# Input loads with semaphores of their own, and a position-bias transfer moved from ScalarE's DMA queue to SyncE's

## The chip, the cores and the metric

The kernel runs on one core of a Trainium2 chip. The core has five engines that run side by side and meet at semaphores: TensorE (PE in the profile; its weight loads are PEld), VectorE (DVE), ScalarE (ACT), GpSimd (POOL) and SyncE (SP). Transfers between DRAM and the on-chip memory run on 16 DMA engines. They are issued from the instruction streams of SP, ACT and POOL; in the profile the queue of SP is q1 and the queue of ACT is q10. The metric is the device time of one execution in microseconds (us), of which less is better.

## The reference, cut to what matters

The reference is a forward pass over 256 tokens of 1024 features in float32: a first block (short convolution and differential attention side by side, cross attention, and a product-key layer that gathers 128 expert rows per token), and a second block of two layers with an MLP each. Only the start of the first block bears on the change:

```python
h = rmsnorm(x, norm_mix_g[l])
proj = h @ w_in[l]
cb, cc, cx, q, k, v, gc, ga = jnp.split(proj, split_points, axis=-1)
...
rel = qpos[:, None] - kpos[None, :]
bias = jnp.transpose(rel_bias[t5_bucket(rel)], (2, 0, 1)).astype(jnp.float32)
logits = jnp.einsum('bqhcd,bkhcd->bhcqk', qi, k).astype(jnp.float32) * scale
logits = logits + bias[None, :, None]
```

The bias of a query and a key depends only on their distance and the head. It is therefore a Toeplitz matrix per head, of 256 x 256 numbers made from one row of 512 numbers. All inputs are in DRAM at the start; the output is written back at the end.

## The kernel before, in words

Every product with a weight matrix is cut into 154 halves of a chunk, each 1024 rows by 256 columns of weights, 1 MB. `load(n)` (L436, issued at L437 by SP) brings half n into `raw`, which has three slots. ScalarE rounds it into `w_hi` (L498, `high_parts`), VectorE makes the rest `w_lo` (L1235, `low_parts`), and TensorE does three products of 16 matmuls each for a half (L886, `half_chunk`): hi by hi, lo by hi, hi by lo. SP waits before `load(n)`, n of 3 or more, until `w_lo` of half n-3 is made (semaphore `lo_ready`), so a load can be issued about two halves before TensorE wants it.

The order in which halves are multiplied is written out by hand: q, k, v, cx and so on, four halves each. Every engine has its instructions in a fixed order, and a wait holds up all that stands behind it on that engine. Results of products go to four PSUM banks in turn (`LIN`), everything else to the other four (`MISC`); `plan()` numbers both.

The start. SP loads x (L440, one DMA of 1 MB) and half 0, then waits for `const_in` (48, that is all three constants) before halves 1 and 2. ACT issues the constants: `consts` with the identity matrix (L483), `vecs` with the gains (L484), `bc` with the lambda vectors, copied to all 128 partitions (L485); then the two inputs of the bias, `rel_sb` (L486) and `onehot` (L487). TensorE waits for the three constants and for x, then turns x (16 transposes, L918) and spreads the inverse roots (L927). VectorE waits for the three constants, does four small operations on `bc` (L1466, L1467), waits for x, and then does `take_norm` (L1253, L1261, the copy L1267, and L1274). Its `w_lo` of half 0 stands between L1261 and L1267. ScalarE waits for x, sums the squares (L511), makes `w_hi` of half 0, and rounds the normed rows (L559).

The bias. After the first two halves of q TensorE computes the row of 512 biases of each of the 8 heads with one float32 matmul (L1010) into a MISC bank, and VectorE copies it to `bias_row` (L1473), which lies on 8 partitions. ScalarE, after its four copies of q, issues the DMA at L643, which writes `bias_row` to DRAM (`scratch`) 128 times per head, each row of 512 numbers 513 numbers after the one before: 1024 rows of 2 KB, 2 MB in all. After four copies of k, ScalarE waits for that write (`bias_out`) and issues two reads (L649) of 1 MB each, which take 256 numbers at a pitch of 512 and so get the Toeplitz matrices of both query blocks. Behind this wait on ScalarE stand the rounding of the next weights and the copies of v. The biases are used by VectorE from the first scores on (L1358), after half 16.

Of the kernel before, what the change touches and what calls it, by code (L numbers as in the profile page):

```python
# [16 lines left out]
P = 128  # L17
D = 1024
S = 256
# [25 lines left out]
AHEAD = 2  # L45
EARLY_SLOTS = 5
EXP_AT = 12


SWA_ORDER = [h for j in range(SWA_TILES) for h in (6 * (j // 3) + j % 3, 6 * (j // 3) + 3 + j % 3)]  # L50
# [36 lines left out]
def plan():  # L87

    lin, last, misc = {}, {}, {}
    half = 0
    seen = {}
    for n, c in enumerate(CHUNKS):

        for norm_ in ROOTED:
            if FIRST_CHUNK[norm_] == n:
                lin["roots", norm_] = len(lin)  # L100
        i = seen.get(c, 0)
        seen[c] = i + 1
        for j in range(2):
            half += 1
            key = (c, 2 * (i % 2) + j) if c.startswith("down") else (c, 2 * i + j)
            lin.setdefault(key, len(lin))
            last[key] = half

    def m(*name):
        misc[name] = len(misc)  # L110

    def norm(n):
        for j in range(4):
            m("xT", n, j)

    def attention(kind, items, group, lag):
        for i in range(min(lag, items)):
            for g in range(group):
                m("S", kind, i * group + g)
        for i in range(items):  # L120
            if i + lag < items:
                for g in range(group):
                    m("S", kind, (i + lag) * group + g)
            if i:
                m("O", kind, i - 1)
            m("T", kind, i)
        m("O", kind, items - 1)

    norm("mix")
    m("bias")  # L130
    attention("diff", HEADS, 2, 1)
    norm("mem")
    for j in range(4):
        m("sub", j)
    norm("mem2")
    for l in "ab":
        m("mkr", l)
    norm("cross")
    attention("cross", CROSS_HEADS, 1, 2)
    norm("ffn")  # L140
    for tb in range(TB):
        for j in range(4):
            m("sc", tb, j)
    norm("mixa")
    for g in range(2):
        for j in range(3):
            m("pool", g, j)
        if g == 0:
            m("mqr", "a")
    attention("mema", MEM_HEADS, 1, 2)  # L150
    norm("mlpa")
    norm("mixb")
    m("kr")
    for j in range(4):
        m("qr", j)
    attention("swa", SWA_HEADS, 1, 2)
    attention("memb", MEM_HEADS, 1, 2)
    norm("mlpb")
    return lin, last, misc


def build(nc, x_in, mem_in, mem2_in, wstream, experts, vecs_in, bc_in, final_g, rel_in, keys_in, pool_in,
# [3 lines left out]
    with ctx:  # L166
# [5 lines left out]
        def sem(name):  # L172
            sems[name] = ctx.enter_context(nc.semaphore(name))
            return sems[name]
# [127 lines left out]
        lin_free = [sem(f"lin_free{i}") for i in range(4)]  # L302
        misc_full = sem("misc_full")
        misc_free = [sem(f"misc_free{i}") for i in range(4)]
        x_in_s = sem("x_in_s")
        mem_in_s = sem("mem_in_s")
        mem2_in_s = sem("mem2_in_s")
        const_in = sem("const_in")
        row_in = sem("row_in")
        bias_out = sem("bias_out")  # L310
        bias_in = sem("bias_in")
# [51 lines left out]
        def misc_bank(key):  # L363
            return banks[4 + MISC[key] % 4]
# [4 lines left out]
        def wait_misc(eng, key):  # L369
            eng.wait_ge(misc_full, MISC[key] + 1)  # L370
# [4 lines left out]
        def empty_misc(ins, key):  # L375
            ins.then_inc(misc_free[MISC[key] % 4], 1)
# [4 lines left out]
        def misc_emptied(eng, key):  # L381
            eng.wait_ge(misc_free[MISC[key] % 4], MISC[key] // 4 + 1)
# [51 lines left out]
        @block.sync  # L434
        def _(sp):
            def load(n):  # L436
                sp.dma_start(raw[:, n % RAW, :, :], wstream[n].rearrange("p (a b) -> p a b", a=KC))\  # L437
                  .then_inc(raw_in[n % RAW], 16)

            sp.dma_start(x[:, :, :], x_in.rearrange("(t p) d -> p t d", p=P)).then_inc(x_in_s, 16)  # L440
            load(0)

            sp.wait_ge(const_in, 48)
            for n in range(1, NHALF):

                if n >= RAW:
                    sp.wait_ge(lo_ready, n + 1 - RAW)
                load(n)

            for j in range(4):  # L450
                lin_emptied(sp, ("downb", j))
            sp.dma_start(out.rearrange("(t p) d -> p t d", p=P), x[:, :, :]).then_inc(out_s, 16)
            sp.wait_ge(out_s, 16)
# [26 lines left out]

        @block.scalar
        def _(act):
            act.dma_start(consts[:, :], consts_in[:, 0:3 * P + TOPK]).then_inc(const_in, 16)  # L483
            act.dma_start(vecs[:, :], vecs_in).then_inc(const_in, 16)  # L484
            act.dma_start(bc[:, :], bass.AP(bc_in.tensor, 0, [[0, P], [1, NBC]])).then_inc(const_in, 16)  # L485
            act.dma_start(rel_sb, rel_in).then_inc(row_in, 16)  # L486
            act.dma_start(onehot, onehot_in).then_inc(row_in, 16)  # L487

            halves = [0]

            def high_parts(upto):

                for n in range(halves[0], min(upto, NHALF)):
                    act.wait_ge(raw_in[n % RAW], 16 * (n // RAW + 1))

                    if n >= HI:
                        act.wait_ge(half_done, n - HI + 1)
                    act.activation(w_hi[:, n % HI, :, :], raw[:, n % RAW, :, :], ACT.Copy).then_inc(hi_ready, 1)  # L498
                halves[0] = max(halves[0], upto)
# [6 lines left out]
            def sum_squares(n, src, row_ready=None):  # L506

                for tb in range(TB):
                    if row_ready:
                        row_ready(tb)  # L510
                    act.activation(xn[:, tb, :] if src is x else junk[:, 4 * tb:4 * tb + 4, :],  # L511
                                   src[:, tb, :] if src is x else src[:, tb, :].rearrange("p (a b) -> p a b", a=4),
                                   ACT.Square, accum_out=stats(n)[1][:, tb:tb + 1]).then_inc(squares, 1)
# [41 lines left out]
            def high_rows(n, buf, k=0):  # L555

                for j in range(4):
                    act.wait_ge(norm_rows, 2 * (norm_pairs(n, k) + j + 1))
                    act.activation(op_hi[:, buf, 2 * j:2 * j + 2, :], norm_t[:, 2 * j:2 * j + 2, :], ACT.Copy)\  # L559
                       .then_inc(norm_hi, 1)  # L560
# [62 lines left out]
                empty_lin(e, key)  # L623


            act.wait_ge(x_in_s, 16)
            sum_squares("mix", x)
            high_parts(1)
            high_rows("mix", 0)

            point(act, "zeros")
            for j in range(4):
# [5 lines left out]
                empty_lin(e, ("q", j))  # L638


            misc_emptied(act, ("bias",))
            head = P * (2 * S + 1)
            act.dma_start(bass.AP(scratch.tensor, 0, [[head, HEADS], [2 * S + 1, P], [1, 2 * S]]),  # L643
                          bias_row.unsqueeze(1).broadcast_to([HEADS, P, 2 * S])).then_inc(bias_out, 16)
            for j in range(4):
                copy_lin(("k", j), k_diff[:, 2 * j:2 * j + 2, :])
            act.wait_ge(bias_out, 16)
            for qb in range(TB):
                act.dma_start(bias[:, :, qb, :], bass.AP(scratch.tensor, S - 1 - P * qb,  # L649
                                                         [[2 * S, P], [head, HEADS], [1, S]])).then_inc(bias_in, 16)  # L650
            for j in range(4):
                copy_lin(("v", j), v_diff[:, :, j * HW:(j + 1) * HW])
            for j in range(4):
# [184 lines left out]
        def _(pe):  # L838
# [70 lines left out]

                return dict(hi_made=made(split_hi), lo_made=made(split_lo))  # L910

            def turn_rows(n, j, src=x):

                b = fill_misc(("xT", n, j))
                for f in range(2):
                    for tb in range(TB):
                        at = (2 * j + f) * P
                        mm = pe.transpose(b[:, f * S + tb * P:f * S + (tb + 1) * P], src[:, tb, at:at + P], ident)  # L918
                mm.then_inc(misc_full, 1)
# [8 lines left out]
                                   start=True, stop=True)  # L928
                mm.then_inc(roots_full, 1)

            def norm(n, src=x):
                for j in range(4):
                    turn_rows(n, j, src)
                spread_roots(n)

            def product_and_norm(src, weight, n, **k):
# [64 lines left out]
                    mm.then_inc(misc_full, 1)  # L1001
                o(items - 1)

            pe.wait_ge(const_in, 48)
            pe.wait_ge(x_in_s, 16)
            norm("mix")
            features(0, **normed("mix"))
            pe.wait_ge(row_in, 32)
            b = fill_misc(("bias",))
            pe.matmul(b[0:8, :], rel_sb, onehot, start=True, stop=True).then_inc(misc_full, 1)  # L1010
            for _ in range(3):
                features(0)
            for _ in range(2):
# [199 lines left out]
        def _(dve):  # L1213
# [246 lines left out]
            do(dve.memset(small[:, 8:9], 1e-5))  # L1460
            at_point(dve.memset(small[:, 9:10], 1e-6), "zeros")

            dve.wait_ge(const_in, 48)
            for j in range(2):
                at = 2 * j * HD
                do(dve.tensor_tensor(bc[:, at:at + HD], bc[:, at:at + HD], bc[:, at + HD:at + 2 * HD], ALU.mult))  # L1466
                dve.tensor_reduce(small[:, j:j + 1], bc[:, at:at + HD], AX.X, ALU.add).then_inc(lam_sums, 1)  # L1467
            dve.wait_ge(x_in_s, 16)
            take_norm("mix", [("mix", 0)], 1)
            low_parts(4)  # L1470

            wait_misc(dve, ("bias",))
            empty_misc(dve.tensor_copy(bias_row, misc_bank(("bias",))[0:8, :]), ("bias",))  # L1473
            low_parts(LAST[("cx", 3)] + 1)
            dve.wait_ge(lam_exps, 1)

# [435 lines left out]
```

## Time and profile before

| | us |
|---|---|
| median of 3 runs | 1864.82 |
| the 3 runs | 1862.05, 1864.82, 1865.51 |
| the profiled execution | 1864.95 |
| its span | 1863.1 |
| mean granted clock of TensorE | 0.962 |

The span is the time from the first to the last recorded instruction; the profiled execution's own time is 1.85 us longer. TensorE is busy for 84% of the span, VectorE for 62%, ScalarE for 40%. The chain of waits is followed back from the last instruction, at each step to what released it, so that its shares say what the end of the kernel waited for. Times inside the kernel are counted from the start of the span.

### The profile page before, as it was taken

The numbers are of one execution on the slowest core, as the hardware profiler recorded it, in microseconds if no ns is written. First come the engines' busy times: TensorE is split into PE (matmuls) and PEld (weight loads), VectorE is DVE, ScalarE is ACT, GpSimd is POOL, SyncE is SP. The second block draws the span as 40 slices with busy tenths as digits, with TensorE's granted clock in tenths as the row PEclk, the third lists the DMA queues.
The fourth block names the chain that finished last, engine by engine and source line by source line (L and its number), as shares of the span: only waits on it lengthen the run. The fifth ranks groups of instructions, "written<-read, shape, count | busy, mean of one in ns | idle before, by whom it ended". The sixth has DMA issues, their size and how long they took to land.

```text
span 1863.1 us, 23407 instructions
## 1 busy us (share of the span) xinstructions
PE 1565.1 (84%) x9254; PEld 1227.5 (66%) x9254; DVE 1149.9 (62%) x2012; ACT 739.4 (40%) x1373; POOL 248.2 (13%) x271
## 2 busy tenths in 40 slices
PE   7798989799898777777877777766999989789998
PEld 6698978699786222322323222246899988589998
DVE  5249777864556667666666766448544558754453
ACT  4143564424433343333334333233455335345532
POOL 0000000000002333333333333300000000000000
PEclk9999989899999999999999999988999999899999
DMA  5663335154248999999999999932255543015552
GB/s 214 158 227 136 140 132 181 69 182 157 91 158 323 422 421 422 422 421 421 421 422 413 423 421 414 420 124 90 101 186 185 186 159 131 12 68 181 184 186 106
DMA packets 64589, 443.84 MB, mean 238 GB/s; under 512 B 6975, under 2 KB 9279, under 8 KB 11872
## 3 DMA queue, kind: packets, MB, share of 16 engines
q0 software_dynamic: 36864, 268.45, 34.8%
q1 hardware_dynamic: 22720, 163.59, 24.4%
q10 hardware_dynamic: 4896, 10.31, 2.1%
q8 instruction: 73, 1.20, 0.3%
q14 instruction: 36, 0.29, 0.0%
HBM read 439.17 MB, written 3.15 MB: 237 GB/s over the span
## 4 chain that ended last, share of the span: by engine, by line
PE 52%; DMA 25%; DVE 14%; ACT 5%; issue 3%; ACTq 0%; POOL 0%; DVEq 0%
PE banks L886 40%; DMA arena<-experts,xn 22%; PE banks L1110 7%; DVE w_lo L1235 3%; DMA scratch<-arena 3%; DVE arena L1650 2%; PE banks L977 1%; PE banks L964 1%; DVE arena L1516 1%; ACT xn L758 1%; PE banks L918 1%; DVE arena L1794 1%; ACT xn L762 1%; ACT w_hi L498 1%; DVE xn L1274 1%
## 5 line engine op out<-in xcount | busy, mean ns | idle before, releaser
L1110 PE MATMUL banks<-arena,xn 128*128 128x512 f32 x1024 | 478.5, 612 | 156.8 <-ACT xn L762 153.7
L1235 DVE TENSOR_TENSOR w_lo<-raw,w_hi 128x2048 fp32r<-128x2048 f32 x154 | 352.2, 2290 | 265.2 <-PE banks L886 204.5
L1110 PEld LDWEIGHTS banks<-arena,xn 128*128 128x128 f32 x1024 | 187.0, 192 | 448.0 <-ACT xn L762 253.2
L1650 DVE CUSTOM_DVE_ANT_0 arena<-arena,banks 128x1024 f32<-128x1024 f32 x256 | 312.3, 1220 | 212.4 <-DMA arena<-experts,xn 209.4
L498 ACT ACTIVATE w_hi<-raw 128x2048 fp32r<-128x2048 f32 x154 | 293.6, 1909 | 175.2 <-PE banks L886 135.6
L473 POOL DMA_INDIRECT arena<-experts,xn x256 | 240.9, 941 | 451.9 <-PE banks L1110 383.4
L886 PE MATMUL banks<-op_hi,w_hi 128*128 128x256 f32 x1520 | 228.2, 291 | 16.7 <-ACT op_hi L559 11.2
L886 PE MATMUL banks<-op_hi,w_lo 128*128 128x256 f32 x1520 | 219.9, 289 | 19.7 <-DVE w_lo L1235 19.7
L886 PEld LDWEIGHTS banks<-op_hi,w_hi 128*128 128x128 f32 x1520 | 202.7, 196 | 26.1 <-issue 17.4
L886 PE MATMUL banks<-op_lo,w_hi 128*128 128x256 f32 x1520 | 217.7, 287 | 0.0
L886 PEld LDWEIGHTS banks<-op_hi,w_lo 128*128 128x128 f32 x1520 | 201.3, 197 | 22.0 <-DVE w_lo L1235 22.0
L886 PEld LDWEIGHTS banks<-op_lo,w_hi 128*128 128x128 f32 x1520 | 200.7, 196 | 0.0
L751 ACT ACTIVATE xn<-xn,stat 128x2 f32<-128x2 f32 x128 | 38.0, 297 | 401.7 <-DVE xn L1650 401.7
L886 PE MATMUL banks<-w_hi,op_hi 128*128 128x256 f32 x944 | 135.6, 287 | 21.6 <-ACT w_hi L498 17.3
L886 PEld LDWEIGHTS banks<-w_hi,op_hi 128*128 128x128 f32 x944 | 123.4, 195 | 23.3 <-issue 23.3
L464 POOL TENSOR_TENSOR stat<-stat,small 128x2 f32<-128x2 f32 x10 | 7.0, 695 | 976.9 <-DVE stat L1253 976.9
L886 PE MATMUL banks<-w_lo,op_hi 128*128 128x256 f32 x944 | 134.9, 286 | 1.2 <-DVE w_lo L1235 1.2
L886 PE MATMUL banks<-w_hi,op_lo 128*128 128x256 f32 x944 | 134.3, 286 | 0.0
L886 PEld LDWEIGHTS banks<-w_lo,op_hi 128*128 128x128 f32 x944 | 123.6, 195 | 1.9 <-DVE w_lo L1235 1.7
L886 PEld LDWEIGHTS banks<-w_hi,op_lo 128*128 128x128 f32 x944 | 123.7, 195 | 0.0
L762 ACT ACTIVATE xn<-consts,xn 128x128 f32<-128x128 f32 x256 | 89.0, 395 | 4.2
L758 ACT ACTIVATE xn<-xn 128x1 f32<-128x1 f32 x256 | 61.6, 288 | 4.2
(206 smaller groups left out, 1173.4 us busy)
## 6 DMA issues: line engine op xcount, KB each, us to landing
raw<-wstream SPq DMA_DIRECT2D x154, 1024.0 KB, 4.8
arena<-experts,xn POOLq DMA_INDIRECT x256, 13.3
scratch<-arena ACTq DMA_DIRECT2D x1, 2048.0 KB
arena<-scratch ACTq DMA_DIRECT2D x2, 1024.0 KB, 9.9
xn<-mem_in ACTq DMA_DIRECT2D x2, 1024.0 KB, 4.9
x<-x_in SPq DMA_DIRECT2D x1, 1024.0 KB, 5.8
arena<-keys_in ACTq DMA_DIRECT2D x1, 1024.0 KB, 4.9
out_dram<-x SPq DMA_DIRECT2D x1, 1024.0 KB, 4.0
```

The costliest lines, as they stand in the source:

```text
L473: pool.indirect_dma_start(rows[:, k % GSLOTS, :], None, experts, bass.IndirectOffsetOnAxis(ap=expert[:, k // PAIRS, at:at + 1], axis=0))\
L498: act.activation(w_hi[:, n % HI, :, :], raw[:, n % RAW, :, :], ACT.Copy).then_inc(hi_ready, 1)
L751: act.activation(gact[:, s:s + 2], dots[:, s:s + 2], ACT.Gelu, scale=stats("ffn")[3][:, k // PAIRS:k // PAIRS + 1]).then_inc(gelu_ready, 1)
L758: act.activation(wact[:, s + e:s + e + 1], gact[:, s + e:s + e + 1], ACT.Copy, scale=weight[:, k // PAIRS, at:at + 1]).then_inc(wact_ready, 1)
L762: act.activation(diag[:, s + e, :], ident, ACT.Copy, scale=wact[:, s + e:s + e + 1])\
L886: mm = pe.matmul(lin_bank(key)[:, tokens_], l, m, start=start, stop=stop, skip_group_check=not (first and last))
L918: mm = pe.transpose(b[:, f * S + tb * P:f * S + (tb + 1) * P], src[:, tb, at:at + P], ident)
L964: mm = pe.matmul(b[:, qb * S:qb * S + seen], l, r[:, 0:seen], start=(n == 0), stop=(n == len(pairs) - 1))
L977: mm = pe.matmul(b[:, e * S + q0:(e + 1) * S], part_(kb), prob_t[:, (ITEM0[kind] + i) % 2, kb * S:(kb + 1) * S - q0], start=(kb == 0), sto ...
L1110: mm = pe.matmul(sums[:, n, :], diag[:, s, :], rows[:, s, D + n * CW:D + (n + 1) * CW], start=False, stop=False, skip_group_check=True)
L1235: dve.tensor_tensor(w_lo[:, n % LO, :, :], raw[:, n % RAW, :, :], w_hi[:, n % HI, :, :].bitcast(F32), ALU.subtract).then_inc(lo_ready, 1)
L1650: dve.tensor_tensor_reduce(u, u, token_rows[k // PAIRS][:, :, :], 1.0, 0.0, ALU.mult, ALU.add, dots[:, s:s + 1]).then_inc(dot_ready, 1)
```

## The change

Three things are edited.

1. x is loaded by two DMAs, one for each block of 128 tokens, with a semaphore each; each constant has its own semaphore. TensorE waits for the identity alone, and for a block of x before its first transpose of it; VectorE for the identity and the gains; ScalarE for a block of x before its squares. VectorE's four operations on `bc` stand behind `low_parts(4)`, and the load of `bc` behind `rel_sb` and `onehot` on ACT. SP waits for the identity and the gains before half 1.
2. The matmul of the bias stands between the 16 transposes and the spreading of the roots, in a LIN bank. ScalarE, instead of VectorE, copies it to `bias_row`, after `w_hi` of half 0.
3. The write to DRAM and the two reads are issued by SP: the write ahead of the wait of `load(5)`, and, ahead of the wait of `load(8)`, the wait for the write and the two reads.

```diff
+BIAS_WRITE_AT = 5
+BIAS_READ_AT = 8
...
+        if n == 0:
+            lin["bias",] = len(lin)
...
     norm("mix")
-    m("bias")
...
-            sp.dma_start(x[:, :, :], x_in.rearrange("(t p) d -> p t d", p=P)).then_inc(x_in_s, 16)
+            for tb in range(TB):
+                sp.dma_start(x[:, tb, :], x_in[tb * P:(tb + 1) * P, :]).then_inc(x_in_s[tb], 16)
             load(0)
 
-            sp.wait_ge(const_in, 48)
+            sp.wait_ge(ident_in, 16)
+            sp.wait_ge(vecs_in_s, 16)
+            head = P * (2 * S + 1)
             for n in range(1, NHALF):
 
+                if n == BIAS_WRITE_AT:
+                    lin_emptied(sp, ("bias",))
+                    sp.dma_start(bass.AP(scratch.tensor, 0, [[head, HEADS], [2 * S + 1, P], [1, 2 * S]]),
+                                 bias_row.unsqueeze(1).broadcast_to([HEADS, P, 2 * S])).then_inc(bias_out, 16)
+                if n == BIAS_READ_AT:
+                    sp.wait_ge(bias_out, 16)
+                    for qb in range(TB):
+                        sp.dma_start(bias[:, :, qb, :],
+                                     bass.AP(scratch.tensor, S - 1 - P * qb,
+                                             [[2 * S, P], [head, HEADS], [1, S]])).then_inc(bias_in, 16)
                 if n >= RAW:
                     sp.wait_ge(lo_ready, n + 1 - RAW)
                 load(n)
...
             act.dma_start(rel_sb, rel_in).then_inc(row_in, 16)
             act.dma_start(onehot, onehot_in).then_inc(row_in, 16)
+            act.dma_start(bc[:, :], bass.AP(bc_in.tensor, 0, [[0, P], [1, NBC]])).then_inc(bc_in_s, 16)
...
-            act.wait_ge(x_in_s, 16)
-            sum_squares("mix", x)
+            sum_squares("mix", x, lambda tb: act.wait_ge(x_in_s[tb], 16))
             high_parts(1)
+            act.wait_ge(bias_rows, 1)
+            empty_lin(act.activation(bias_row, lin_bank(("bias",))[0:8, :], ACT.Copy), ("bias",))
             high_rows("mix", 0)
...
-            misc_emptied(act, ("bias",))
-            head = P * (2 * S + 1)
-            act.dma_start(bass.AP(scratch.tensor, 0, [[head, HEADS], [2 * S + 1, P], [1, 2 * S]]),
-                          bias_row.unsqueeze(1).broadcast_to([HEADS, P, 2 * S])).then_inc(bias_out, 16)
...
-            act.wait_ge(bias_out, 16)
-            for qb in range(TB):
-                act.dma_start(bias[:, :, qb, :], bass.AP(scratch.tensor, S - 1 - P * qb,
-                                                         [[2 * S, P], [head, HEADS], [1, S]])).then_inc(bias_in, 16)
...
-            pe.wait_ge(const_in, 48)
-            pe.wait_ge(x_in_s, 16)
-            norm("mix")
+            pe.wait_ge(ident_in, 16)
+            norm("mix", rows_in=x_in_s, beside=bias_of_distances)
             features(0, **normed("mix"))
-            pe.wait_ge(row_in, 32)
-            b = fill_misc(("bias",))
-            pe.matmul(b[0:8, :], rel_sb, onehot, start=True, stop=True).then_inc(misc_full, 1)
...
-            dve.wait_ge(const_in, 48)
+            dve.wait_ge(ident_in, 16)
+            dve.wait_ge(vecs_in_s, 16)
+            take_norm("mix", [("mix", 0)], 1)
+            low_parts(4)
+            dve.wait_ge(bc_in_s, 16)
```

## Rows read from the trace of the kernel before

**Rows 1.** The page, part 4: shares of the chain that ended last, by engine.
```profile
PE 52%; DMA 25%; DVE 14%; ACT 5%; issue 3%; ACTq 0%; POOL 0%; DVEq 0%
```

**Rows 2.** The chain of waits, 0 to 130 us: start, us, what.
```profile
1.73 7.99 DMA bc<-bc_in
...
31.80 0.95 PE banks L1010 x2
...
45.13 47.40 DMA scratch<-arena
```

**Rows 3.** The timeline, 44 to 125 us: start, length, what [idle before, releaser].
```profile
50.26 0.60 ACT L622 ACTIVATE arena<-banks 128x512 f32<-128x512 f32 x1 [2.31 <-PE banks L886]
...
56.02 0.60 ACT L622 ACTIVATE arena<-banks 128x512 f32<-128x512 f32 x1 [3.36 <-PE banks L886]
...
66.12 1.92 ACT L498 ACTIVATE w_hi<-raw 128x2048 fp32r<-128x2048 f32 x1 [9.51 <-DMA raw<-wstream]
...
93.69 1.91 ACT L498 ACTIVATE w_hi<-raw 128x2048 fp32r<-128x2048 f32 x1 [21.67 <-issue]
...
95.74 2.05 PE L886 MATMUL banks<-w_hi,op_hi 128*128 128x256 f32 x8 [14.51 <-ACT w_hi L498]
...
104.87 0.60 ACT L622 ACTIVATE arena<-banks 128x512 f32<-128x512 f32 x1 [4.69 <-PE banks L886]
```

**Rows 4.** The timeline, 0 to 45 us.
```profile
9.38 1.91 ACT L498 ACTIVATE w_hi<-raw 128x2048 fp32r<-128x2048 f32 x1 [0.63 <-DMA raw<-wstream]
...
9.76 3.68 PE L918 MATMUL banks<-consts,x 128*128 128x128 f32 x16 [9.76 <-DMA bc<-bc_in]
...
10.52 0.16 DVE L1253 TENSOR_SCALAR stat<-stat 128x2 f32<-128x2 f32 x1
...
11.96 2.29 DVE L1235 TENSOR_TENSOR w_lo<-raw,w_hi 128x2048 fp32r<-128x2048 f32 x1
...
14.16 0.42 DVE L1267 COPY arena<-banks 128x256 f32<-128x256 f32 x1
```

**Rows 5.** The page, part 6: DMA issues, KB each, median us to landing.
```profile
bc<-bc_in ACTq DMA_DIRECT2D x1, 134.0 KB, 8.0
...
vecs<-vecs_in ACTq DMA_DIRECT2D x1, 62.5 KB, 7.7
```

**Rows 6.** SP's timeline, 22 to 24 us (`load(4)`), then its time to landing.
```profile
22.66 0.33 SPq L437 DMA_DIRECT2D raw<-wstream  x1
...
DMA to landing us min/median/max: 4.7/4.7/4.7
```

**Rows 7.** Line L437, windows 52 to 54 and 73 to 75 us: landings.
```profile
DMA to landing us min/median/max: 16.9/16.9/16.9
...
DMA to landing us min/median/max: 19.6/19.6/19.6
```

**Rows 8.** The DMA view, 82 to 84 us: packets, then by queue (packets, MB, share).
```profile
DMA packets 50, 0.10 MB, mean 51 GB/s; under 512 B 0, under 2 KB 0, under 8 KB 50
...
q10 hardware_dynamic: 50, 0.10, 46.0%
```

**Rows 9.** The DMA view, 3 to 5, then 6.5 to 8.5 us: queue of SP.
```profile
q1 hardware_dynamic: 141, 0.58, 71.4%
...
q1 hardware_dynamic: 97, 0.77, 90.9%
```

**Rows 10.** The DMA view, 94 to 100 us: the reads on ACT's queue.
```profile
q10 hardware_dynamic: 1720, 1.74, 97.0%
```

**Rows 11.** Windows: PE, PEld, DVE, ACT, POOL busy, granted clock, DMA share, GB/s.
```profile
12.00:17.00 5.00, 2.36 (x14) 2.00 (x12) 4.96 (x10) 1.26 (x2) 0.00 (x0) 0.97 1.03 415
...
95.00:102.00 7.00, 6.07 (x27) 5.80 (x28) 4.58 (x2) 5.17 (x5) 0.00 (x0) 0.50 1.03 341
```

More of the change, by code:

```diff
@@ L304, in build @@
         misc_free = [sem(f"misc_free{i}") for i in range(4)]
-        x_in_s = sem("x_in_s")
+        x_in_s = [sem(f"x_in_s{tb}") for tb in range(TB)]
         mem_in_s = sem("mem_in_s")
         mem2_in_s = sem("mem2_in_s")
-        const_in = sem("const_in")
+        ident_in = sem("ident_in")
+        vecs_in_s = sem("vecs_in_s")
+        bc_in_s = sem("bc_in_s")
+        bias_rows = sem("bias_rows")
         row_in = sem("row_in")
@@ L482, in _ @@
         def _(act):
-            act.dma_start(consts[:, :], consts_in[:, 0:3 * P + TOPK]).then_inc(const_in, 16)
-            act.dma_start(vecs[:, :], vecs_in).then_inc(const_in, 16)
-            act.dma_start(bc[:, :], bass.AP(bc_in.tensor, 0, [[0, P], [1, NBC]])).then_inc(const_in, 16)
+            act.dma_start(consts[:, :], consts_in[:, 0:3 * P + TOPK]).then_inc(ident_in, 16)
+            act.dma_start(vecs[:, :], vecs_in).then_inc(vecs_in_s, 16)
             act.dma_start(rel_sb, rel_in).then_inc(row_in, 16)
             act.dma_start(onehot, onehot_in).then_inc(row_in, 16)
+            act.dma_start(bc[:, :], bass.AP(bc_in.tensor, 0, [[0, P], [1, NBC]])).then_inc(bc_in_s, 16)
             halves = [0]
@@ L910, in split_made, with turn_rows @@
                 return dict(hi_made=made(split_hi), lo_made=made(split_lo))
-            def turn_rows(n, j, src=x):
+            def turn_rows(n, j, src=x, rows_in=None):
                 b = fill_misc(("xT", n, j))
-                for f in range(2):
-                    for tb in range(TB):
+                for tb in range(TB):
+                    if rows_in:
+                        pe.wait_ge(rows_in[tb], 16)
+                    for f in range(2):
                         at = (2 * j + f) * P
@@ L929, in spread_roots, with bias_of_distances, norm @@
                 mm.then_inc(roots_full, 1)
-            def norm(n, src=x):
+            def bias_of_distances():
+                pe.wait_ge(row_in, 32)
+                pe.matmul(lin_bank(("bias",))[0:8, :], rel_sb, onehot, start=True, stop=True).then_inc(bias_rows, 1)
+            def norm(n, src=x, rows_in=None, beside=None):
                 for j in range(4):
-                    turn_rows(n, j, src)
+                    turn_rows(n, j, src, rows_in if j == 0 else None)
+                if beside:
+                    beside()
                 spread_roots(n)
@@ L1467, in _ @@
                 dve.tensor_reduce(small[:, j:j + 1], bc[:, at:at + HD], AX.X, ALU.add).then_inc(lam_sums, 1)
[L1468 to L1473, printed above, removed]
             low_parts(LAST[("cx", 3)] + 1)
```

## The prediction

> **What bounds the kernel now.** I read the shares of the chain first: 52% TensorE, 25% DMA [rows 1]. Most of the DMA share belongs to the expert gathers, which nothing here touches, so I went to the chain of the first 130 us. The reader is to see two long DMA pieces in it [rows 2]. One is the load of `bc`, 7.99 us from 1.73: it lands at 9.72, and the transposes start at 9.76 [rows 4], though they need only the identity and x. The other is the write of the bias, 47.40 us from 45.13 to 92.53. ScalarE waits for it with the rounding of the next weights behind the wait: 21.67 us idle, and TensorE 14.51 us [rows 3]. Elsewhere TensorE does a half of weights in 5.76 us (the copies at 50.26 and 56.02 follow the ends of halves 4 and 5 [rows 3]). The copy at 104.87 follows the end of half 10; from half 5's end at 56.02, five halves at 5.76 would have ended at 84.82. So the bias costs 104.87 - 84.82 = 20.05 us now: 14.5 of waiting, about 3.4 of half clock after it (half 10 took 9.13 us, 95.74 to 104.87, where the granted clock was 0.50, the 1.2 GHz level [rows 11]), and about 2 where loads came late, as the 9.51 us wait of ScalarE before 66.12 shows [rows 3]. Both stalls look removable; the question is what the write does in the queue of the weights.
>
> **The start.** TensorE may begin about 3 us earlier, with the second block of x. But the copy of the roots at 14.16 stands behind `w_lo` of half 0 on VectorE [rows 4]. `w_hi` of half 0 starts at 9.38 on a landing of its weights and ends at 11.29; x and half 0 are the same bytes in the same order on the same queue, so I keep that. VectorE starts its chain when `vecs` lands, 1.21 + 7.7 = 8.9 [rows 5], 1.6 us earlier than the 10.52 at which `take_norm` started behind the four small operations [rows 4], and has made the diagonals by about 10.4 (now they are done at 11.96, when `w_lo` starts). So `w_lo` runs from 11.30 to 13.60, and the copy comes at 13.60 instead of 14.16: 0.56 us gained, not 3. Bounds: 0 (if the weights land later) and 1.6 (all of VectorE's lead). The value is nearest to the rows of `w_hi` and `w_lo`. The bias matmul leaves its place between halves 1 and 2, 0.95 us [rows 2]. In its new place the latest time for its inputs is the landing of `bc` before, 9.72, since they are now issued ahead of it: it ends by about 10.9, ahead of the copy at 13.60. ScalarE's copy of it, 0.6 us as its other copies [rows 3], fits between the end of `w_hi` at 11.29 and the first normed rows at about 15; what it displaces there is nothing. If that cover went, it would cost 0.6. The four operations on `bc`, about 0.9 us, move behind `w_lo` of half 3, where VectorE idles 3 to 4 us per half.
>
> **The write in SP's queue.** `load(4)` is issued at 22.66 and lands 4.7 us later, 27.36 [rows 6]; with the 0.56, 22.10 and 26.8. The write is issued right behind it, ahead of the wait of `load(5)`, so it begins at 26.8, where now it is issued at 45.13 [rows 2]. What does it take? With nothing beside it, from 82 to 84 us, it moves 50 packets in 2 us, 51 GB/s, on a mean share of 46% of the 16 engines, that is 7.4 of them [rows 8]. It has 1024 packets: 1024 / 25 per us = 41.0 us. This agrees with the 47.40 under the weights of three or four loads. Eight rows of source on about eight busy engines, 16 times 8 packets each: the weights that are spread over all 16 have half of theirs on those eight.
>
> A rule of the Trainium skill bears on this row: in "DMA: Bandwidth & Descriptors", section "Why a DMA increments its semaphore by 16 and not by 1", the number of DMA engines is the largest up to 16 that divides the slowest dimension of both patterns. By it the 8 heads give 8 engines, and the write would take the same time from any queue; the 46% agrees.
>
> Does a load behind the write pass it? SP's queue shows x and half 0, issued one behind the other: from 3 to 5 us 141 packets with 0.58 MB, 4.1 KB each, which are rows of x, and from 6.5 to 8.5 us 97 packets with 0.77 MB, 8 KB each, rows of the weights [rows 9]. The queue does them in order. So `load(5)`, issued near 27.9, has its packets on the eight engines behind the write, from 26.8 + 41.0 = 67.8 on. Its own transfer at 415 GB/s takes 1.05 / 0.415 = 2.5 us [rows 11]: it lands at 70.4. `w_hi` takes 1.91 [rows 4]: 72.4, and half 5 starts. TensorE had ended half 4 at 50.26 - 0.56 - 0.95 = 48.75. It stands for 23.6 us, more than the 14.51 that the change removes from ScalarE's wait, and the first matmuls after it run at the half clock again: half 5 as half 10 did before, 9.13 us, then five at 5.76. Half 10 ends at 72.4 + 9.13 + 28.8 = 110.3 where it ended at 104.87: +5.4 us. The start's gains, 0.95 of TensorE's and most of its earlier begin, are lost in the stall, since only the time at which `load(4)` is issued carries over, and that is in the sum.
>
> **Loads 6 and 7** stand behind `load(5)` at 2.5 us each: 72.9 and 75.4, in time for halves at 81.5 and 87.3. SP's wait at n = 8 ends when the write lands, 68; the reads are issued then and stand behind `load(7)` on the eight engines. They took 1.74 MB in 6 us [rows 10], so 2.1 MB in 7.2 us: 82.6. `load(8)`, issued when `w_lo` of half 5 is made (74.7), lands at 85.1, is rounded after half 5 ends at 81.5 and by 87.0, and half 8 begins at 72.4 + 9.13 + 11.52 = 93.1. 6 us are spare; if they went, each further one costs one. VectorE wants the bias after half 16. ScalarE no longer stands still for the write. Bank numbers shift by one; each key still waits for the one four ahead.
>
> Bounds of the unknown terms: the write 41.0 us, at least 35 (the 47.40 less 2.5 for each of five loads beside it, if nothing of them overlapped) and at most the 47.40; the clock after the stall 0 to 3.4 us lost. With the ends of both and of the start's gain: -5 to +12. The point at which stage and kernel come out as before is a write of 35.6 us.
>
> The sum is 1864.95 + 5.4 = 1870.3 us against the profiled execution, which is 0.13 above the median of 1864.82; I take 1870.3.
>
> **The rivals.** *The loads pass the write* (12%), as they do now between two queues. Speaks for it: a load beside the write landed in 16.9 and 19.6 us [rows 7], not 41. Against it: that was another queue, and rows 9 show order within one. Then halves go on at 5.76 or nearly: the 20.05 us and the 1.5 of the start come back, less some 3 for late loads: 1846.
>
> The Trainium skill has a sentence that speaks for this rival: "DMA: Bandwidth & Descriptors", section "Issuing engines are not separate DMA queues", says that transfers run on the same 16 engines and interleave whichever engine started them. By it the move alone would cost nothing, near 1846. Its section "Queues, rings and completion order" says that an engine takes the descriptors of one ring in order, which gives the 1870.
>
> *The write is quicker in this queue* (8%): packets that follow loads overlap with them. It decides on the other side from a write of 35.6 us down by 1 us per us; under 17 us `load(5)` is rounded before 48.75 (26.8 + 17 + 2.5 + 2.0), nothing stands, and the time is 1864.95 - 20.05 - 1.5 = 1843. Against it: with its own packets alone around it, it made 25 per us [rows 8].
>
> *The reads too hold the weights up* (10%): if they take 6 us longer than 7.2, `load(8)` comes late and, with the clock, 5 us are added: 1875.
>
> *The change gives nothing to the stage*, both stalls equal (the rest within 0.2%) is part of my forecast's lower edge.
>
> **How the numbers follow.** Forecast 70%, its own range 1866 to 1875 (granted clock after the stall and in later stages, landing of half 0). 0.2% is 3.7 us, about what a measurement can tell from no change. Faster: 0.12 + 0.08 = 0.20. Within: a fifth of the forecast's 70%, 0.14. Slower: the rest and the third rival, 0.66. The range 1860 to 1877 leaves out the two fast rivals.
>
> **What would show it.** Right: a DMA piece scratch<-arena of about 45 us from 23 in the chain, ScalarE's `w_hi` of half 5 idle for over 20 us on raw<-wstream near 70, q1 with 50 packets per 2 us between 30 and 67, the ACT copy of half 10 near 110. The start right: L1267 near 13.6. Wrong: weights of 8 KB flowing in full beside the write, or a write of under 30 us.

## The result, and the profile after

The changed kernel takes 1869.42 us (median of 8 runs, 1868.24 to 1870.79); the kernel before, timed again beside it, 1863.99 (8 runs, 1860.6 to 1865.51). The ratio is 1.0032, 95% interval 1.0023 to 1.0041: the change costs 4 to 8 us. The forecast was 1870.3. The profiled execution took 1869.23 us with a span of 1867.4, 4.3 longer than the span before. All comparisons in this document are between fast executions; one of the four of `both_on_act` below took 4153.29 us at a mean granted clock of 0.406 and is left out of its ratio.

The chain of waits of the changed kernel, 0 to 130 us (start, us, what), answers to [rows 2]:

```profile
1.16 5.33 DMA x<-x_in
...
9.77 1.80 PE banks L948 x2
...
13.70 0.43 DVE arena L1284
...
25.60 2.30 DVE w_lo L1252
...
27.92 41.31 DMA raw<-wstream
...
69.26 1.92 ACT w_hi L517
```

The two long pieces of before are gone, the load of `bc` and the write of the bias. In their place stands one load of weights, half 5, issued at 27.92 and landed 41.31 us later. The reader should note that the chain does not name the write: it names the transfer behind it. What held that transfer up stands in the timeline and the DMA view.

SP's timeline and, below it, that of the other engines (start, length, what [idle before, releaser]):

```profile
22.57 0.85 SPq L457 DMA_DIRECT2D scratch<-arena  x1
...
66.75 3.52 SPq L462 DMA_DIRECT2D arena<-scratch  x2
69.26 1.91 ACT L517 ACTIVATE w_hi<-raw 128x2048 fp32r<-128x2048 f32 x1 [30.99 <-DMA raw<-wstream]
...
71.31 2.05 PE L898 MATMUL banks<-op_hi,w_hi 128*128 128x256 f32 x8 [22.79 <-ACT w_hi L517]
...
80.35 0.60 ACT L641 ACTIVATE arena<-banks 128x512 f32<-128x512 f32 x1 [3.59 <-PE banks L898]
...
109.15 0.60 ACT L641 ACTIVATE arena<-banks 128x512 f32<-128x512 f32 x1 [3.36 <-PE banks L898]
```

The write is issued at 22.57 and SP goes on to the reads at 66.75, that is when it has landed. TensorE stands still for 22.79 us where it stood for 14.51 [rows 3]. Half 5 ends before the copy at 80.35 and half 10 before that at 109.15, where the copy of half 10 stood at 104.87 [rows 3]: 4.28 us later. The spans of these two executions differ by 4.3, so the difference is made in this stage, and what comes after it adds and takes away nothing in sum.

The DMA view, 54 to 56 us, as [rows 8]:

```profile
DMA packets 50, 0.10 MB, mean 51 GB/s; under 512 B 0, under 2 KB 0, under 8 KB 50
...
q1 hardware_dynamic: 50, 0.10, 46.3%
```

It is the same rate as before, 50 packets in 2 us and 46% of the engines, now on q1, the queue of the weights. But this window does not show all that happens beside the write. From 28 to 48 us the same view says:

```profile
DMA packets 653, 2.17 MB, mean 108 GB/s; under 512 B 15, under 2 KB 15, under 8 KB 514
```

So 139 packets here are of 8 KB or more, the size of the weights' rows [rows 9]: one is on q8, the queue of the instructions, and the others passed while the write was still running. From 28 to 62 us there are 192 on q1. The three loads behind the write have 384 packets in all. Exactly half of them had moved, and none of the three loads had landed. That is what a write that occupies eight of the 16 engines, each of which takes the queue in order, would leave: a load's packets on the other eight engines pass, and those on the same eight wait.

### The profile page after: what moved, and what is told of

Same layout as the page of the kernel before. It is cut to its first block, busy times and chain, and to the rows that moved or that the text cites. A ratio compares the mean times of both kernels' runs of the same rounds, so it can differ in the third digit from the quotient of the medians.

```text
span 1867.4 us, 23409 instructions
## 1 busy us (share of the span) xinstructions
PE 1568.0 (84%) x9254; PEld 1229.2 (66%) x9254; DVE 1149.5 (62%) x2011; ACT 739.1 (40%) x1374; POOL 248.2 (13%) x271
## 4 chain that ended last, share of the span: by engine, by line
PE 54%; DMA 24%; DVE 13%; ACT 4%; issue 3%; POOL 0%; DVEq 0%; ACTq 0%; SPq 0%
PE banks L898 41%; DMA arena<-experts,xn 22%; PE banks L1127 7%; DVE w_lo L1252 3%; DMA raw<-wstream 2%; DVE arena L1665 2%; PE banks L985 1%; PE banks L998 1%; DVE arena L1531 1%; ACT xn L770 1%; PE banks L932 1%; DVE arena L1809 1%; ACT xn L774 1%; ACT xn L763 0%; PE banks L1102 0%
```

## The experiments

All times are medians on the chip of their group, with the kernel before timed on the same chip. Differences to it are taken from the ratio.

### Are the reads part of it?

```diff
-                if n == BIAS_READ_AT:
-                    sp.wait_ge(bias_out, 16)
...
             for j in range(4):
                 copy_lin(("v", j), v_diff[:, :, j * HW:(j + 1) * HW])
+            act.wait_ge(bias_out, 16)
+            for qb in range(TB):
+                act.dma_start(bias[:, :, qb, :], ...).then_inc(bias_in, 16)
```

> The changed kernel with the two reads taken out of SP's queue and issued by ScalarE after its four copies of v. Theory (the write alone, ahead of load 5 in SP's queue, makes the stall; the reads fit into spare time): half 10 still ends near 109.1, 1869.4 us, within 1. Rival (the reads ahead of load 8 cost part of it): some 3 to 5 us faster.

Measured: 1868.42 us, ratio 1.0032 (1.0018 to 1.0046), the same as the changed kernel. Its `load(5)` took 42.00 us, and half 10 ended before a copy at 108.86. The reads cost nothing that this can tell (the copy after half 10 comes 0.3 us earlier); the rival in which they hold up `load(8)` and cost 3 to 5 us is out.

### The write on the other queue

```diff
             empty_lin(act.activation(bias_row, lin_bank(("bias",))[0:8, :], ACT.Copy), ("bias",))
+            lin_emptied(act, ("bias",))
+            act.dma_start(bass.AP(scratch.tensor, 0, [[head, HEADS], [2 * S + 1, P], [1, 2 * S]]),
+                          bias_row.unsqueeze(1).broadcast_to([HEADS, P, 2 * S])).then_inc(bias_out, 16)
...
             for j in range(4):
                 copy_lin(("k", j), k_diff[:, 2 * j:2 * j + 2, :])
+            act.wait_ge(bias_out, 16)
+            for qb in range(TB):
+                act.dma_start(bias[:, :, qb, :], ...).then_inc(bias_in, 16)
...
-                if n == BIAS_WRITE_AT:
...
-                if n == BIAS_READ_AT:
...
```

> The changed kernel with the write issued by ScalarE right after its copy to bias_row (near 12.5 us, 10 us earlier than SP did) and the reads by ScalarE after its copies of k; SP issues weights only. Theory (order within one queue): loads 5 to 7 no longer stand behind the write, the 22.8 us stall and the half clock after it go, late loads cost up to 4: half 10 ends at 83 to 87, 1843 to 1847 us. The write, from 14, lands near 60, before ScalarE asks for it at 66. Rival (the write holds the weights by its load on the DMA engines, whatever the queue): load 5 still lands 20 us or more late and the time stays above 1855.

Measured: 1850.22 us, ratio 0.9929 (0.9909 to 0.9949), 13 us faster than before and 19 faster than the changed kernel. The write standing ahead of the loads in one queue was the greater part of the loss; that it also starts 10 us earlier here is not what helps, as `write_at_3` below shows. But it is 3 us above the end of what I expected, and the timeline of ScalarE says why:

```profile
33.06 1.91 ACT L507 ACTIVATE w_hi<-raw 128x2048 fp32r<-128x2048 f32 x1 [6.14 <-DMA raw<-wstream]
...
45.06 1.92 ACT L507 ACTIVATE w_hi<-raw 128x2048 fp32r<-128x2048 f32 x1 [5.44 <-DMA raw<-wstream]
...
56.14 1.91 ACT L507 ACTIVATE w_hi<-raw 128x2048 fp32r<-128x2048 f32 x1 [7.92 <-DMA raw<-wstream]
```

Loads beside the write still come late: in its chain one takes 19.12 us and another 18.79, a third takes 14.1, against 4.7 alone [rows 6]. Here a slow transfer on the other queue does not stop the loads, it makes each three to four times as long. TensorE waits 3.74 us before 58.19, and works at half rate again after it (eight matmuls in 2.04 us instead of 1.12). So the rival of a load on the DMA engines, whatever the queue, is right for a small part.

### The start alone, and the bias alone

`start_only` is the kernel before with edit 1 and nothing of edits 2 and 3. `bias_only` is the changed kernel with the start of before:

```diff
-            pe.wait_ge(ident_in, 16)
-            norm("mix", rows_in=x_in_s, beside=bias_of_distances)
+            pe.wait_ge(const_in, 48)
+            pe.wait_ge(x_in_s, 16)
+            norm("mix", beside=bias_of_distances)
```

> The kernel before with the first edit alone: x in two DMAs, a semaphore for each constant, the load of bc and the four operations on it later; the bias exactly as before. Theory (VectorE's w_lo of half 0 sets the start): the copy of the roots comes 0.5 us earlier and everything with it: 0.5 us faster than before, 1863.5. Rival (TensorE's earlier transposes count): 3 us faster, 1861.

> The changed kernel with the start as in the kernel before (one DMA for x, const_in, bc first), with the moved matmul, copy, write and reads. Theory: all of the loss is here and the start gives 0.5 to 1: 1870, 0.5 to 1 slower than the changed kernel. Rival (the start's edits are part of the loss): 1868 or less.

Measured: `start_only` 1863.76 us, ratio 0.9999 (0.9989 to 1.0009). `bias_only` 1870.44, ratio 1.0046 (1.0029 to 1.0063). The start by itself is worth nothing that its timing can tell; in its trace the copy after half 10 comes at 103.55, 1.3 us before the 104.87 of before, and 1.3 us lie inside that interval. The spans, 1863.2 and 1863.1, do not have it any more. The loss is in edits 2 and 3: alone they cost 8.6 us by the ratio. Whether that is more than with the start the times do not tell, since the two intervals overlap. For what the start gives them I had expected 0.5 to 1; in this stage the traces have 2.6 (the copy after half 10 at 111.78 against 109.15), of which 1.0 is left in the spans (1868.4 against 1867.4). The chain of `bias_only` shows the reason:

```profile
9.59 3.67 PE banks L929 x16
13.26 1.80 PE banks L945 x2
15.06 1.17 PE banks L938 x4
...
16.35 0.43 DVE arena L1282
...
30.18 42.32 DMA raw<-wstream
```

With the transposes from 9.59 on, the bias matmul (L945) and the spreading of the roots (L938) come behind them one after the other, and the copy of the roots at 16.35 waits for TensorE. In the changed kernel the transposes are done by 9.8, and the copy at 13.70 waits for `w_lo` of half 0. The early start is what hides the moved matmul.

### The write ahead of load 3

```diff
-BIAS_WRITE_AT = 5
+BIAS_WRITE_AT = 3
```

> The changed kernel with the write ahead of load 3 instead of load 5; nothing else. Theory (order in SP's queue): the write stands behind loads 1 and 2 (16.5) and ends at 57.5, load 3 lands at 60, half 3 starts at 62.1 at half clock, 9.1 us, then seven halves of 5.76: half 10 ends at 111.5 where it ends at 109.1 now: 1871.7, 2.3 slower. Rival (an earlier write is an earlier end, the stall shrinks with its start by 9 us): 1860.

Measured: 1867.82 us, ratio 1.0026 (1.0015 to 1.0038). It is not told apart from the changed kernel's 1.0032, so the 2.3 us expected are not there, nor the rival's 9 gained. The order holds, in the chain:

```profile
13.97 43.47 DMA raw<-wstream
```

What was off is the time at which `load(3)` lands, 57.44 instead of 60. Loads 1 and 2 were issued from 7.06 on, since `vecs` lands at 7.0 and not at 8.9, so the packets of the write begin near 14.3 instead of 16.5 and end near 54.4. With the landing at 57.44 the forecast for the end of half 10 is 108.9; the copy came at 108.45. Issued 10 us sooner (12.12 against 22.57), the write wins nothing: the same 41 us stand in front of a load for which only about two halves of work are in hand.

### Why does the write take 41 us?

```diff
-        bias_row = part(13312, 512)[0:8, :]
+        bias_row = part(13312, 512)
+        rel_rep = part(12416, P)[0:BUCKETS + 1, :]
...
-                    sp.dma_start(bass.AP(scratch.tensor, 0, [[head, HEADS], [2 * S + 1, P], [1, 2 * S]]),
-                                 bias_row.unsqueeze(1).broadcast_to([HEADS, P, 2 * S])).then_inc(bias_out, 16)
+                    sp.dma_start(bass.AP(scratch.tensor, 0, [[8 * (2 * S + 1), P], [2 * S + 1, 8], [1, 2 * S]]),
+                                 bias_row.unsqueeze(1).broadcast_to([P, 8, 2 * S])).then_inc(bias_out, 16)
...
+            act.activation(rel_rep.rearrange("p (a b) -> p a b", a=8),
+                           rel_sb.unsqueeze(2).broadcast_to([BUCKETS + 1, 8, P // 8]), ACT.Copy).then_inc(rel_wide, 1)
...
-                pe.matmul(lin_bank(("bias",))[0:8, :], rel_sb, onehot, ...)
+                pe.matmul(lin_bank(("bias",)), rel_rep, onehot, ...)
```

> The changed kernel with the bias rows computed onto 128 partitions (each head 16 times, its weights widened on ScalarE) and the write, still 1024 rows of 2 KB in SP's queue ahead of load 5, going out from 128 partitions. Theory (the write is slow because 8 source rows give 8 busy DMA engines, 0.32 us a packet): 64 packets an engine, 20.5 us, written by 47; load 5 lands near 49.5, half 5 starts near 51.5 instead of 71.3: 1846 to 1850 us. Rival (writes of this pitch to DRAM are limited to 51 GB/s in all): no change, 1869.

Measured: 1848.79 us, ratio 0.9928 (0.9910 to 0.9947). SP's timeline has the write and the reads, which wait for it:

```profile
22.79 0.61 SPq L459 DMA_DIRECT2D scratch<-arena  x1
...
46.15 3.04 SPq L464 DMA_DIRECT2D arena<-scratch  x2
```

`load(5)` took 21.20 us instead of 41.31, and TensorE waited 2.68 us. The same bytes in the same 1024 rows can leave faster than at 51 GB/s. This kernel changed two things, though: how many source rows the write has, and with them perhaps how many engines carry it, and from where in the on-chip memory they take it. `apart8` and `apart4` hold the first fixed: they keep eight source rows, and place them elsewhere (each head is computed 4 or 16 times for that):

```diff
-                                 bias_row.unsqueeze(1).broadcast_to([HEADS, P, 2 * S])).then_inc(bias_out, 16)
+                                 bias_row[::4, :].unsqueeze(1).broadcast_to([HEADS, P, 2 * S])).then_inc(bias_out, 16)
```

(`apart4` has `[::16, :]`). `even_rows` holds both fixed and changes only the pitch in DRAM, `2 * S + 1` to `2 * S + 64`, and that of the reads with it.

> The changed kernel with the 8 bias rows on partitions 0, 4, 8, ... 28 instead of 0 to 7 (each head computed 4 times); the write is the same pattern of 8 source rows, 1024 rows of 2 KB in SP's queue ahead of load 5. Theory P (the source rows lie so close that they share the paths out of the on-chip memory; the kernel sixteen moved up to 164 packets in 2 us, with single packets of a twelfth of a us): apart they run 8 at full rate, 10 to 14 us in all, load 5 lands by 40 to 44, no stall: 1842 to 1845 us. Theory E (8 rows give 8 busy engines at 0.32 us a packet): 41 us as before, 1869. The Trainium skill, SBUF - State Buffer, section on the DMA port swizzle, puts partitions 0 to 3 on one port and 4 to 7 on another, and 0, 4, ... 28 on eight ports: by it P holds.

> As apart8, but each head computed 16 times and the source rows on partitions 0, 16, 32, ... 112. Theory E: 41 us for the write, 1869. Theory P, if partitions 32 apart share a path: half the way between, 20.5 us, load 5 lands near 49.5, 1846 to 1850. Theory P, if only neighbours share: as apart8. The port table of the same page of the Trainium skill puts these eight on four ports.

> The changed kernel with the rows in DRAM 576 numbers (2304 bytes) apart instead of 513 (2052 bytes), reads at a pitch of 575. Theory A (the write is slow because its rows start at odd addresses): the write takes less than half, load 5 lands by 46, 1842 to 1848. Theories P and E: no change, 1869.

Measured: `apart8` 1850.71 us, ratio 0.9930 (0.9913 to 0.9946); `apart4` 1851.48, ratio 0.9933 (0.9916 to 0.9950); `even_rows` 1869.62, ratio 1.0032 (1.0020 to 1.0043). SP's timelines of `apart8`, then of `even_rows`:

```profile
22.71 0.85 SPq L459 DMA_DIRECT2D scratch<-arena  x1
...
49.78 2.67 SPq L464 DMA_DIRECT2D arena<-scratch  x2
```

```profile
22.81 0.85 SPq L457 DMA_DIRECT2D scratch<-arena  x1
...
66.24 3.52 SPq L462 DMA_DIRECT2D arena<-scratch  x2
```

From issue to landing the write takes 27 us with its eight source rows apart and 43 with them side by side. The pitch in DRAM does not matter to the slow write; whether it would to the quicker ones was not run. Theory E, that eight rows give eight engines at 0.32 us a packet, falls: `apart8` has the same eight rows. What falls is the pace, not the count of eight engines, which nothing here contradicts. It is the rows' nearness that costs. Theory P is right in kind and wrong in size. It asked for 10 to 14 us, and for a difference between `apart8` and `apart4` if partitions 32 apart share a path; both have written about 22 us after `load(4)` has landed, where the changed kernel takes 40, and their `load(5)` takes 24.15 and 24.80 us.

The DMA view of `apart4` from 28 to 30 us, of `apart8` from 44 to 46, and of `apart8` from 30 to 32:

```profile
DMA packets 152, 0.31 MB, mean 156 GB/s; under 512 B 0, under 2 KB 0, under 8 KB 152
...
DMA packets 163, 0.35 MB, mean 173 GB/s; under 512 B 4, under 2 KB 4, under 8 KB 161
...
DMA packets 91, 0.40 MB, mean 201 GB/s; under 512 B 0, under 2 KB 0, under 8 KB 56
```

In the first two windows the write has the DMA engines nearly to itself and moves 76 to 79 packets per us, three times the 25 of the slow one; at that pace 1024 packets would take 13 us, within what theory P asked for. Not every such window is as quick: from 44 to 46 us `apart4` moves 122, with nothing beside them. In the third, 35 packets of weights pass beside it and it falls to 28 per us. The slow write kept its 25 per us with the weights beside it or without. So the 22 us are no steady pace: the loads that now flow beside the write take their share of them. How large that share is no run separates.

The Trainium skill, "SBUF — State Buffer", section "Door 1: The DMA port swizzle", puts partitions 0 to 7 on two ports, those of `apart4` on four and those of `apart8` on eight. The step from two to four ports agrees in kind: the write takes about half the time. That eight bring nothing more is not explained by it. Nor is the pace a property of the ports alone: `sixteen` moved 313 packets of the write from 28 to 30 us and 164 from 30 to 32, with nothing beside them in the second window. What limits the write once its rows are apart stays open.

### What can be had

`sixteen_split` cuts the write of `sixteen` into two of 1 MB, ahead of loads 5 and 6. `sixteen_on_act` and `apart8_on_act` issue the write of `sixteen` or of `apart8` on ScalarE's queue right after the copy, with the reads after the copies of k, as in `both_on_act`.

```diff
-                if n == BIAS_WRITE_AT:
+                if n in (BIAS_WRITE_AT, BIAS_WRITE_AT + 1):
...
+                    i = n - BIAS_WRITE_AT
+                    sp.dma_start(bass.AP(scratch.tensor, 4 * i * (2 * S + 1), [[8 * (2 * S + 1), P], [2 * S + 1, 4], [1, 2 * S]]),
+                                 bias_row.unsqueeze(1).broadcast_to([P, 4, 2 * S])).then_inc(bias_out, 16)
```

> The kernel sixteen with its write cut in two of 1 MB, ahead of loads 5 and 6. There load 5 lands at 48.2 and half 5 starts 1.7 us late. Theory: 10 us of write ahead of each load fits into the two halves that a load is issued early: no wait of TensorE before half 8, 2 to 3 us faster than sixteen, 1846. Rival (the sum of both writes counts, they only delay the loads later): 1848.8, as sixteen.

> The write from 128 partitions, but issued by ScalarE right after its copy (12.5) and the reads by ScalarE after its copies of k, SP issuing weights only. With eight engines load 3 took 19.12 us beside such a write. Theory (what is left of the loss in both_on_act is loads that share their engines with the write): the write takes 20 to 28 us from 14, one load lands up to 10 us late, half 3 hardly waits: 1845 to 1848. Rival (a write on another queue slows each load by as much, whatever the number of engines): 1850, as both_on_act.

> The source rows of apart8 with the write issued by ScalarE right after its copy (near 12.5) and the reads by ScalarE after its copies of k; SP issues weights only. Theory P: the write takes 10 to 15 us beside loads 1 to 3, nothing waits: 1841 to 1843, as sixteen_on_act or a little better. Theory E: as both_on_act, 1850.

Measured: `sixteen_split` 1843.91 us, ratio 0.9900 (0.9883 to 0.9916); `sixteen_on_act` 1842.79, ratio 0.9891 (0.9874 to 0.9907); `apart8_on_act` 1842.72, ratio 0.9892 (0.9875 to 0.9908). The last two are 20 us faster than before, about the 20.05 us that the bias cost there; in the trace of `sixteen_on_act` the copy after half 10 stands at 83.01, 21.9 us earlier than before, so that some of it is the start's and the moved matmul's. The chain of `sixteen_on_act`:

```profile
15.20 0.64 ACT op_hi L570
...
15.97 95.80 PE banks L901 x768
111.77 2.62 PE banks L989 x16
```

TensorE works through 16 halves without a gap. Cutting the write in two was worth 5 us by the medians where 2 to 3 were expected: besides the wait of 2.68 us, the half rate behind it goes too, and the chain of `sixteen_split` has the 16 halves in 96.03 us without a gap.

## Why the prediction was right, point by point

- **Order in the queue.** Shown. `load(5)` landed at 69.23 (forecast 70.4) behind a write of 1024 packets; the landings of its neighbours were 38.1 and 32.4 us after their issue. The order is not that of the whole queue, which "The queue does them in order" could be read as: half of the packets of these three loads passed the write. The forecast's next sentence had it right, a load waits for its packets behind the write on the eight engines. With the write on the other queue the same stage has no such stall.
- **The write takes 41.0 us.** In the changed kernel's trace it is issued 0.4 us after `load(4)`, which lands 4.9 us after 22.20, at 27.1, and SP passes its wait for the write at 66.75: 40 us. The number came from [rows 8] and held. Its explanation did not hold as a pace: `apart8` has the same number of source rows and the same pattern and takes about half. Eight busy engines fit the 192 packets that passed; that their own speed set the 41 us does not. I read a mean share of 46% as the pace of each engine; the share says only that they were occupied, by moving or by waiting for something that they share.
- **The stall.** Forecast 23.6 us, measured 22.79. The half clock behind it: half 5 took 9.04 us (71.31 to 80.35) for 9.13. Half 10 ended at 109.1 for 110.3. The 1.1 us are the earlier landing of `load(5)`.
- **The start.** The copy of the roots came at 13.70 for 13.60, set by `w_lo` of half 0 as said, and `load(4)` was issued at 22.20 for 22.10. Two inner terms were off and did not show. `vecs` landed at 7.0, not 8.9: I took the 7.7 us from issue to landing of [rows 5] as fixed. It is 5.7 in the changed kernel and in `start_only`, which have the new start, and 7.6 in `bias_only` with the old one; whether by the place of `bc` or by x in two transfers is not separated. And the bias matmul took 1.80 us in the chain, not the 0.95 of [rows 2]. The gap to the copy at 13.70 covered it; in `bias_only`, where it does not, the price appears.
- **Saved on TensorE and lost again.** TensorE ended half 4 at 48.5 (forecast 48.75), ahead of before, and the stall swallowed the lead, as the sum had it.
- **The reads** stood behind `load(7)` and held up nothing (`reads_late`).
- **The rivals.** No load landed ahead of the write. The prediction's sign against itself, weights of 8 KB flowing in full beside the write, came half: half of them flowed, and it changed nothing, since a load counts only when it is complete. Had the loads had another queue, `both_on_act` says 1850, not the 1846 I gave: I priced the late loads at 3 us, and they cost about 7.

The runs bear out the likeliest case for its own reason, with one cause inside it corrected.

## What to carry to other kernels

Before moving a transfer to another queue, divide its packets by its rate when it runs alone, and compare that time with how far ahead the queue's other transfers are issued: here 41 us against two halves of 5.76. If it does not fit, it belongs on a queue whose transfers nobody waits for, or in pieces that each fit. When a transfer is slow at a steady rate with half of the engines busy, look at where its rows lie in the on-chip memory before blaming its size: spreading the source over more partitions cost a wider matmul and one small copy. It brought 19 us with the write in SP's queue (`apart8`), and 7 more than the other queue alone (`apart8_on_act` against `both_on_act`), 20 us in all against the kernel before.

## What the runs showed of the hardware that I had not expected

**Issuing can block.** An issue of a load on SP takes 0.33 us [rows 6]. Behind the write the issue of `load(5)` took 2.96 us and that of `load(6)` 8.18. Line L443 of the changed kernel, window 33 to 35 us:

```profile
L443 SPq DMA_DIRECT2D raw<-wstream x1: 8177/8177/8177, 33.7 to 33.7; - x1
...
DMA to landing us min/median/max: 38.1/38.1/38.1
```

On SP this cost nothing that the chain shows, since the loads had to wait for the write anyway. On ScalarE it would have held up its other work, since each engine's instructions have a fixed order; no run here has a block of that length there.

**A matmul at half rate under a full clock in the records.** In the changed kernel the two passes of the bias matmul took 1.87 us against 1.02 in `both_on_act`, and eight matmuls at 18.69 took 1.91 us. That is the length which they also have at 75.42, behind the stall, where the record for 71 to 78 us has a granted clock of 0.54, near the 1.2 GHz level. But for the early stretches the windows say (PEclk is the third number from the end):

```profile
9.00:12.00 3.00, 3.00 (x8) 0.96 (x7) 0.84 (x3) 2.30 (x2) 0.00 (x0) 1.00 0.93 357
16.00:24.00 8.00, 8.00 (x37) 7.21 (x38) 6.07 (x9) 5.34 (x5) 0.00 (x0) 1.00 0.33 119
```

In the kernel before the same matmuls of half 0 ran as slowly (1.91 us at 19.16) with 0.57 in the record. So near the start of these executions the recorded clock and the lengths of the matmuls do not agree. No run shows which of them is at fault; for a sum of times the lengths are what counts.
